# Expert result rows stored by GpSimd with an index and a bound per row, gathers bounded the same way, and two reorderings in a scan

**Profile.** How to read it: one execution, slowest core, us unless ns; L and a number is a source line. 1 busy time by engine, 2 the same in 40 slices (tenths; PEclk the granted TensorE clock), 3 DMA queues, 4 the chain that set the end, 5 groups by cost and what they waited for, 6 DMA issues and landing times.

```text
span 2356.2 us, 23658 instructions
## 1 busy us (share of the span) xinstructions
PE 2100.0 (89%) x9320; PEld 1390.3 (59%) x9320; DVE 1123.4 (48%) x1607; ACT 674.1 (29%) x1029; POOL 162.5 (7%) x172
## 2 busy tenths in 40 slices
PE   6999997987777778889899999899769898999998
PEld 2544443322222226667688888777557676888886
DVE  1866853120111106894465555577684464433434
ACT  3123422110100105313232232243573432322321
POOL 0011101023000023000000000000120000000000
PEclk8999998999999988989899999999889998999999
DMA  9746565999999994212344544223432222232321
GB/s 390 276 143 223 201 263 179 403 428 427 428 427 426 429 402 152 81 63 72 125 163 150 186 169 160 101 90 125 144 108 90 72 90 71 93 104 89 107 90 54
DMA packets 119377, 459.19 MB, mean 195 GB/s; under 512 B 8020, under 2 KB 17272, under 8 KB 104056
## 3 DMA queue, kind: packets, MB, share of 16 engines
q1 hardware_dynamic: 92856, 369.85, 41.3%
q0 software_dynamic: 21312, 79.73, 9.6%
q10 hardware_dynamic: 5120, 8.39, 1.0%
HBM read 436.88 MB, written 21.06 MB: 194 GB/s over the span
## 4 chain that ended last, share of the span: by engine, by line
PE 68%; DMA 14%; DVE 6%; issue 4%; ACT 3%; DVEq 2%; POOLq 1%; POOL 1%; SPq 0%; PEldq 0%; ACTq 0%; PEld 0%
PE PS L739 14%; PE PS L742 14%; PE PS L743 14%; DMA work<-in_w_gu 7%; PE PS L825 5%; DMA ring<-in_w_gu 3%; PE PS L1111 3%; PE PS L1130 2%; DMA work<-in_ada_w_2T 2%; PE PS L954 2%; PE PS L1239 2%; PE PS L759 2%; PE PS L762 2%; PE PS L763 2%; POOLq L623 1%
## 5 line engine op out<-in xcount | busy, mean ns | idle before, releaser
L743 PE MATMUL PS<-work_f32r,work_f32r 128*128 128x512 f32 x1440 | 562.6, 391 | 0.0
L739 PE MATMUL PS<-work_f32r,work_f32r 128*128 128x512 f32 x768 | 301.2, 392 | 8.0 <-DVE work_f32r L2802 8.0
L2076 DVE TENSOR_TENSOR ring_f32r<-ring,work_f32r 128x2048 fp32r<-128x2048 f32 x100 | 228.0, 2290 | 165.8 <-ACT work_f32r L1497 165.6
L743 PEld LDWEIGHTS PS<-work_f32r,work_f32r 128*128 128x128 f32 x1440 | 271.8, 189 | 56.5
L742 PE MATMUL PS<-work_f32r,ring_f32r 128*128 128x512 f32 x768 | 300.5, 391 | 0.0
L1497 ACT ACTIVATE work_f32r<-ring 128x2048 fp32r<-128x2048 f32 x100 | 189.9, 1910 | 315.2 <-DMA ring<-in_mlp_w 246.3
L739 PE MATMUL PS<-h_f32r,work_f32r 128*128 128x512 f32 x672 | 264.2, 393 | 4.0 <-DVE norm_buf L2788 4.0
L742 PE MATMUL PS<-h_f32r,ring_f32r 128*128 128x512 f32 x672 | 262.3, 390 | 0.0
L1111 PE MATMUL PS<-work 128*64 128x512 f32 x752 | 186.6, 646 | 65.0 <-DMA work<-in_w_gu 60.6
L2369 DVE TENSOR_TENSOR work<-work,PS 128x256 f32<-128x256 f32 x32 | 13.5, 422 | 337.2 <-ACT work L1709 337.2
L739 PEld LDWEIGHTS PS<-work_f32r,work_f32r 128*128 128x128 f32 x768 | 145.3, 189 | 38.5 <-issue 8.6
(11 more groups left out here) (414 smaller groups left out, 2794.3 us busy)
## 6 DMA issues: line engine op xcount, KB each, us to landing
work<-in_w_gu SPq DMA_DIRECT2D x47, 2048.0 KB, 23.7
ring<-in_mlp_w SPq DMA_DIRECT2D x64, 1024.0 KB, 5.3
work<-in_w_dn SPq DMA_DIRECT2D x24, 2048.0 KB, 28.0
ring<-in_w_gu SPq DMA_DIRECT2D x16, 2048.0 KB, 23.5
work<-in_ada_w_2T POOLq DMA_DIRECT2D x48, 512.0 KB, 3.9
work<-in_ada_w_2T POOLq DMA_DIRECT2D x16, 1536.0 KB, 6.9
ring<-in_m_w_in SPq DMA_DIRECT2D x20, 1024.0 KB, 5.1
work<-in_w_adaT POOLq DMA_DIRECT2D x8, 2048.0 KB, 10.1
```

The lines of the kernel that those rows point to most:

```text
L739: mm = nc.tensor.matmul(PS[:, bank + k, :], f32r(w_of), f32r(hi(c)), start=first and c == 0, stop=False)
L743: mm = nc.tensor.matmul(PS[:, bank + k, :], f32r(w_of), f32r(lo(c)), start=False, stop=last and c == 3)
L2076: tt(f32r(ring[:, s, at, :]), ring[:, s, at, :], f32r(tiles[s][:, at, :]), ALU.subtract).then_inc(w_split, 1)
```

**Starting point.**

| what | value |
|---|---|
| time, median of 3 runs | 2352.12 us (2350.67 to 2356.09) |
| the profiled execution's own time | 2357.93 us |
| its span | 2356.2 us |
| TensorE busy | 2100.0 us (89%) |
| VectorE, ScalarE, GpSimd busy | 1123.4, 674.1, 162.5 us |
| bytes moved by DMA | 459.19 MB, mean 195 GB/s |
| experts, 440 to 870 us of the span | 427 to 428 GB/s, DMA share 1.01 to 1.02 |
| mean granted TensorE clock | 0.949 of full speed |

**Task.**

```python
def hier_moe(h, w_rg, b_rg, w_re, b_re, w_gate, w_up, w_down):
    ...
    expert = grp[:, None] * EXPERTS_PER_GROUP + top_idx     # 2 experts per token, 32 experts
    ...
    def expert_block(args):
        tok, wt, e = args
        xb = h_pad[tok]
        y = (jax.nn.silu(xb @ w_gate[e]) * (xb @ w_up[e])) @ w_down[e]
        return y * wt[:, None]
    ...
    return out[:t]
```

**Modification.** The filled rows of experts 0 to 27 are stored by GpSimd with an indirect DMA per expert. `y_at` holds for each of 128 partitions (64 places x 2 halves of a row) the number of the half row in `y_rows`, and a number past the bound where the place is empty; such rows are left out. Experts 28, 29 and the looped pair are still stored by ScalarE's queue. The gathers from the third pair on (`pr >= 2`) get the bound T - 1, so empty places keep what lies in the buffer. `y_rows` is zeroed whole: two more fills of 4 MB each, issued by SyncE when one and two attention heads have their values. The powers of the S5 matrices, which GpSimd made in one run ahead of gather 6, are spread over gathers 6 to 10. VectorE makes `y_at` in three small operations. In the scan, two convolution activations come ahead of a group of decay gaps, and two products of the next chunk come between the weights of the first.

```diff
+            for n in range(1, 3):
+                sp.wait_ge(pv_mm, n)
+                sp.dma_start(y_rows[(n - 1) * P * 8:n * P * 8, :].rearrange("(p r) (q n) -> p (r q) n", p=P, n=256),
+                             zeros[:].unsqueeze(1).broadcast_to([P, 32, 256])).then_inc(zero_and_late_y, 16)
...
             for s in range(2):
-                sp.wait_ge(y_stored[s], pairs * 32 + 32 * (STATIC_E // 2))
+                sp.wait_ge(y_stored[s], 16 * (POOL_E // 2))
+            sp.wait_ge(zero_and_late_y, pairs * 64 + 32 * (STATIC_E - POOL_E + 2))
...
-            pool.wait_ge(zero_row, 32)
+            pool.wait_ge(zero_and_late_y, 64)
...
+            y_halves = y_rows.rearrange("r (n d) -> (r n) d", n=2)
+
+            def store_filled(e):
+                if e == 0:
+                    pool.wait_ge(route_ready, 4)
+                pool.wait_ge(y_ready, e + 1)
+                pool.indirect_dma_start(y_halves, bass.IndirectOffsetOnAxis(y_at[:, e:e + 1].bitcast(U32), 0), yb[:, e % 2, :],
+                                        None, bounds_check=2 * P * BPAIRS - 1, oob_is_err=False).then_inc(y_stored[e % 2], 16)
 
             for pr in range(1, STATIC_E // 2):
                 if pr == 6:
...
-                    for n in range(1, S5_J + 1):
-                        times(c_last if n == S5_J else c_early[:, n, :, :], c_early[:, n - 1, :, :], lam_r, lam_i, True)
-                    pool.sem_inc(s5_set, 1)
+                elif 6 < pr <= 6 + S5_J:
+                    n = pr - 6
+                    times(c_last if n == S5_J else c_early[:, n, :, :], c_early[:, n - 1, :, :], lam_r, lam_i, True)
+                    if n == S5_J:
+                        pool.sem_inc(s5_set, 1)
                 if pr >= 2:
                     pool.wait_ge(xT_mm, pr - 1)
-                pool.indirect_dma_start(xb[:, pr % 2, :], None, h_rows, bass.IndirectOffsetOnAxis(idx_all[:, pr:pr + 1], 0)) \
-                    .then_inc(xb_loaded[pr % 2], 16)
-            pool.wait_ge(route_ready, 3)
+                pool.indirect_dma_start(xb[:, pr % 2, :], None, h_rows, bass.IndirectOffsetOnAxis(idx_all[:, pr:pr + 1], 0),
+                                        bounds_check=T - 1 if pr >= 2 else T, oob_is_err=False).then_inc(xb_loaded[pr % 2], 16)
+                if pr >= 3:
+                    for e in (2 * pr - 6, 2 * pr - 5):
+                        store_filled(e)
+            for e in range(STATIC_E - 6, POOL_E):
+                store_filled(e)
+            pool.wait_ge(route_ready, 4)
...
-                if e:
+                if e > POOL_E:
                     store_result((e - 1) % 2, e, slice((e - 1) * CAP, e * CAP))
...
             gaps(0, 0)
-            gaps(0, 1)
             conv_silu(22)
             conv_silu(23)
+            gaps(0, 1)
...
+            ts(row_empty, count, col("y_place", 0), float(2 ** 20), ALU.is_le, ALU.mult)
...
+            stt(row_empty, expert_id, float(2 * CAP), row_empty, ALU.mult, ALU.add)
+            dve.drain()
+            ts(y_at[:], row_empty, col("y_place", 1), None, ALU.add).then_inc(route_ready, 1)
...
-            for g in range(M2_G):
-                weights(0, g)
+            weights(0, 0)
+            weights(0, 1)
+            times_dt(1, 0)
+            times_dt(1, 1)
+            weights(0, 2)
+            weights(0, 3)
```

More of the change, by code:

```diff
@@ L42 @@
 W_RING = 8
+POOL_E = STATIC_E - 2
 NMOD = 6
@@ L78 @@
     ("conv_b", 24), ("m2_d", 16), ("m2_norm", 16), ("fin", 8), ("dt_bias", 1), ("a_log", 1),
-    ("lam_re", 32), ("lam_im", 32), ("log_dt", 32), ("in_group", 2),
+    ("lam_re", 32), ("lam_im", 32), ("log_dt", 32), ("in_group", 2), ("y_place", 2),
 ):
@@ L216, in build @@
         e2, e_sum, dest, first_place = rt(TC), rt(TC), rt(2, TC), rt(TC, 2)
+        row_empty = rt(EXPERTS)
         assert routing_at[0] <= 32768
@@ L219, in build @@
         idx = sb("idx", [P, 1], U32)
+        y_at = sb("y_at", [P, EXPERTS], I32)
         slot_at = sb("slot_at", [P, 2, TC], U32)
@@ L328, in build @@
         head_done, x1_ready, out_stored = sem("head_done"), sem("x1_ready"), sem("out_stored")
-        idx_filled_and_y0, zero_row, route_mm = sem("idx_filled_and_y0"), sem("zero_row"), sem("route_mm")
+        idx_filled_and_y0, zero_and_late_y, route_mm = sem("idx_filled_and_y0"), sem("zero_and_late_y"), sem("route_mm")
         tok_mm, routing_evac, rows_stored = sem("tok_mm"), sem("routing_evac"), sem("rows_stored")
@@ L430, in _ @@
             sp.dma_start(h_rows[T:T + 1, :].rearrange("o (q n) -> o q n", n=256),
-                         zeros[0:1, :].unsqueeze(1).broadcast_to([1, 4, 256])).then_inc(zero_row, 16)
+                         zeros[0:1, :].unsqueeze(1).broadcast_to([1, 4, 256])).then_inc(zero_and_late_y, 16)
             sp.dma_start(y_rows[EXPERTS * CAP:BPAIRS * P, :].rearrange("(p r) (q n) -> p (r q) n", p=P, n=256),
-                         zeros[:].unsqueeze(1).broadcast_to([P, 4 * SPILL * CAP // P, 256])).then_inc(zero_row, 16)
+                         zeros[:].unsqueeze(1).broadcast_to([P, 4 * SPILL * CAP // P, 256])).then_inc(zero_and_late_y, 16)
+            for n in range(1, 3):
+                sp.wait_ge(pv_mm, n)
+                sp.dma_start(y_rows[(n - 1) * P * 8:n * P * 8, :].rearrange("(p r) (q n) -> p (r q) n", p=P, n=256),
+                             zeros[:].unsqueeze(1).broadcast_to([P, 32, 256])).then_inc(zero_and_late_y, 16)
             sp.wait_ge(pv_mm, HEADS)
@@ L444, in _ @@
                 if n == 12:
-                    sp.wait_ge(route_ready, 3)
+                    sp.wait_ge(route_ready, 4)
                     sp.dma_start(c_last.rearrange("p a h -> p (a h)"), A["s5_c"]).then_inc(in_late, 16)
@@ L1153, in _ @@
             static_down(STATIC_E - 1)
-            pe.wait_ge(route_ready, 3)
+            pe.wait_ge(route_ready, 4)
             pairs = pe.value_load(route_i[0:1, 2 * BPAIRS:2 * BPAIRS + 1], min_val=1, max_val=1 + SPILL // 2)
@@ L1703, in _ @@
             tokens_turned(0, 0)
-            act.wait_ge(route_ready, 3)
+            act.wait_ge(route_ready, 4)
             pairs = act.value_load(route_i[0:1, 2 * BPAIRS:2 * BPAIRS + 1], min_val=1, max_val=1 + SPILL // 2)
@@ L1717, in store_result @@
                 for n in range(2):
-                    act.dma_start(y_rows[row, n * 512:(n + 1) * 512], yb[CAP * n:CAP * (n + 1), s, :]).then_inc(y_stored[s], 16)
+                    act.dma_start(y_rows[row, n * 512:(n + 1) * 512], yb[CAP * n:CAP * (n + 1), s, :]).then_inc(zero_and_late_y, 16)
             for e in range(STATIC_E):
@@ L2373, in result @@
                 if stored is not None:
-                    dve.wait_ge(y_stored[s], stored)
+                    dve.wait_ge(*stored)
                 nc.vector.tensor_copy(yb[:, s, :], PS[:, 5 + s, :]).then_inc(y_ready, 1)
@@ L2444, in _ @@
                 if e:
-                    result((e - 1) % 2, e, 32 * ((e - 1) // 2) if e > 2 else None)
-            result((STATIC_E - 1) % 2, STATIC_E, 32 * ((STATIC_E - 1) // 2))
+                    result((e - 1) % 2, e, (y_stored[(e - 1) % 2], 16 * ((e - 1) // 2)) if e > 2 else None)
+            result((STATIC_E - 1) % 2, STATIC_E, (y_stored[(STATIC_E - 1) % 2], 16 * ((STATIC_E - 1) // 2)))
             with dve.Fori(0, pairs) as i:
@@ L2451, in _ @@
                 for s in range(2):
-                    result(s, i * 2 + (STATIC_E + s + 1), i * 32 + 32 * (STATIC_E // 2))
+                    result(s, i * 2 + (STATIC_E + s + 1), (zero_and_late_y, i * 64 + 32 * (STATIC_E - POOL_E + 2)))
             dve.wait_ge(experts_done, 1)
@@ L2758, in _ @@
                     mask_cb(c + 1)
-                    times_dt(c + 1, 0)
-                    times_dt(c + 1, 1)
+                    if c:
+                        times_dt(c + 1, 0)
+                        times_dt(c + 1, 1)
                     add_y(c, 0)
@@ L2896, in _layout @@
         "log_dt": states(np.repeat(np.asarray(a["s5_log_dt_2"][0])[:, None], 64, 1)),
+        "y_place": np.stack([np.arange(P) % CAP, 2 * (np.arange(P) % CAP) + np.arange(P) // CAP], 1).astype(np.float32),
         "in_group": np.stack([np.arange(P) // HP % 2 == g for g in range(2)], 1).astype(np.float32),
```

**Effect.** Change in run time: -0.22%.

The changed kernel takes 2347.47 us, the median of 20 runs (2341.48 to 2354.95); the kernel before, run beside it, 2352.48 us (20 runs, 2347.5 to 2357.01). The ratio is 0.9978, with a 95% interval of 0.9969 to 0.9987: faster by 5.2 us (3.1 to 7.3), where 13 were forecast. The execution profiled after took 2350.49 us, with a span of 2348.8 us.

The account below looks back on a forecast made before the run. The DMA engines were taken to bound the expert stage, at 427 GB/s, with TensorE keeping some 13 us of slack in 60. Sum: 2352 - 16.6 + 5 - 1 = 2339 us, range 2329 to 2350.

Parts of the forecast that it names:

- the price of the zero fills: In attention: two more fills should meet about two modulation-weight loads on the chain, 2.5 us more each, 5 us.
- The bytes of the empty places: In the expert stage: 7.1 MB fewer stored and gathered, at 427 GB/s, should take 16.6 us off.
- The rival that a row past the bound costs as much as a moved one: Expert stage keeps its length, fills cost 5 us or up to 10: 2357 to 2362 us; chance of slower 0.09.
- The scan: In the scan: a product of 0.61 us leaves the chain; 1 us gained was counted for both reorderings.

**Why the prediction was too high in its gain.**

The change was forecast to bring 13 us (2339 us), and it brought 5.2 us (ratio 0.9978). Its direction and the mechanism of its largest term, fewer bytes in a stage that the DMA engines bound, were right. The step that failed is the price of the zero fills, put at 5 us and measured at 8 to 9 us. The expert stage also gave less than forecast, by about as much in the profiled executions, but there the parts are less well resolved.

**Main cause: the zero fills took back more than half of what the experts gave.** For the two added fills of 4 MB during attention the forecast took two of the 512 KB loads of modulation weights, on the chain of waits, at 2.5 us more each, 5 us. It read this off one load of the kernel before, 6.41 instead of 3.88 us, as the one that starts with the 4 MB fill there. That load starts 5.7 us behind the fill; the one issued with the fill took 8.6 us, and four in a row took 6.4 to 8.6, three of them off the chain. The loads are a chain with two buffers, and with three fills in a row the DMA engines are at a share of 1.02 to 1.07 from 220 to 270 us in the trace after: five loads on the chain take 6.7 to 8.5 us there, and the loads behind the fills 3.6 to 4.1. TensorE is busy 41.13 instead of 48.14 us between 250 and 300 us. With nothing but the two fills moved to where the DMA engines stood idle, the kernel took 2338.0 us, 9.2 us less than the changed kernel (4.5 to 13.9); with nothing but the two fills added, the kernel before became 8.2 us slower (4.9 to 11.5); weighted together the two give an estimate of 8.5 us (5.8 to 11.2), against the 5 forecast. The Trainium skill, page "DMA: Bandwidth & Descriptors", section "Issuing engines are not separate DMA queues", says that transfers started by SyncE, ScalarE and GpSimd end up on the same 16 engines and interleave. The trace agrees: the loads of GpSimd's queue on the chain take 6.7 to 8.5 us while the fills of SyncE's queue run.

**The bytes of the empty places: sized about right.** The forecast was 7.1 MB and 16.6 us. The bytes are 7.12 MB, by the queue totals with and without the bounds. With the same kernel storing and gathering every row the time was 2361.9 us, 13.6 us more than the changed kernel; in the profiled executions of these two, which both met the shortage described below, the expert stage took 506.0 instead of 493.3 us, 12.7 us. The rival that a row past the bound costs as much as a moved one is out. The packets of left-out rows remain (125361 in either kernel), and the missing 3 to 4 us may be theirs; that was not measured by itself, and the interval of the 13.6 us, some 4 us to either side, takes in 16.6, so nothing need be missing.

**A cost that the forecast did not have: the order at the start of the expert stage.** It took the stage as bound by DMA from its start. The stage begins with small transfers of GpSimd: scatters that write the list of token numbers, and the first gather of rows. In the profiled execution after, large weight loads were issued just ahead of the last scatter and of the gather, which took 9.10 and 8.84 us; the second pair of experts then began late, and the DMA engines fell to a share of 0.55 for 10 us. An execution of the same code up to the scan, with the weights just behind both, had 4.69 and 6.20 us, no shortage, and an expert stage of 486.4 instead of 493.3 us. With SyncE made to hold its weights until the scatters had landed, the profiled execution had no shortage, and none of nine runs was above 2350 us, where 8 of 20 were. The median moved by no more than the intervals leave open (0.9970 against 0.9978). So this is a cost of some executions, about 7 us in each; how many of them is open, since only profiled executions show the order, and that the order is its cause rests on these few traces. The kernel before with the same wait kept its time (0.9996).

**The scan: right in sign, too small.** Forecast 1 us for both reorderings; the stretch that they touch went from 101.6 to 97.6 us, and with the old order put back alone the changed kernel took 2354.4 us, 5.2 us more (1.6 to 8.8), and that stretch 103.4 us. The forecast counted one product of 0.61 us. Which of the two reorderings brings the rest was not separated.

**The sum.** Forecast: -16.6 + 5 - 1 = -12.6 us. By the parts of the eight profiled executions, one of each kernel: -12.1 for the experts, the shortage in one of the four executions that leave rows out included, +9.3 for all ahead of the experts, -3.1 for all that follows them: -5.9 us, against 5.2 measured. So the fills cost 4.3 us more than forecast, and the experts gave 4.5 us less, of which the shortage is 1.7; the scan gave some 2 us more. That the sum comes so near is in part luck: with the shortage in none or in all of the executions it would be -7.6 or -1.1 us.

**What to carry to other kernels.**

Price added traffic by how long it holds the DMA engines at their full share and by how many serial loads fall into that time, not by one load that lies on the chain beside a smaller burst; then look for a stretch in which the engines are idle, as here, where moving 8 MB of zeros was worth some 9 us. Leaving out empty rows by a bound paid nearly by its bytes here, where the DMA engines are the limit (13.6 us measured, 16.6 by the bytes). Where small dependent transfers (an index, a gather) start a stage, see which large loads are issued within a microsecond or two of them, and in more than one profiled execution.

**What the runs showed of the hardware that was not expected.**

- Rows left out by a bound keep their packets: 23552 in GpSimd's queue with and without the bound, 7.12 MB fewer, and 1728 more packets under 512 B over the whole program.
- Two 2 MB loads issued 0.10 us ahead of the last index scatter or 1.39 us behind it went with a landing of that scatter of 9.10 or 4.69 us, in two executions that run the same code up to the scan. The difference goes back to 16 matmuls just ahead of the first pair of experts, whose end the two loads followed by 7.1 us in both executions: they took 8.57 and 10.04 us, at a granted TensorE clock of 0.83 and 0.71 of full speed (a mix of the two levels, 2.4 and 1.2 GHz), after a stretch of 12.2 us in which TensorE was busy for 3.10 us in both. The execution with the higher clock had its weights out earlier, and the longer expert stage.
